# A scan of two hybrid transformer layers: the state's decay on GpSimd, and the pieces between the levels dealt out anew

## The chip, the cores and the metric

The kernel runs on one core of a Trainium2 chip. The metric is the device time of one execution in microseconds, the median of several runs. PE is TensorE, DVE is VectorE, ACT is ScalarE, POOL is GpSimd. All data are float32; every matmul of the program stands as two in the profile, so that counts of matmuls there are twice those of the program.

## What is computed

The reference runs two layers over 768 tokens, 256 of context and 512 latent ones. A layer is a modulated norm, one projection into three groups of heads (latent attention, gated delta rule in both directions, pooling), an output projection and a mixture of experts. The change touches the gated delta rule alone:

```
def gated_delta_chunked(q, k, v, g, beta, s0):
    qc, kc, vc, bc = chunks(q), chunks(k), chunks(v), chunks(beta)
    gc = jnp.cumsum(chunks(g), axis=-1)
    decay = jnp.exp(jnp.where(incl, gc[..., :, None] - gc[..., None, :], -jnp.inf))
    kb = kc * bc[..., None]
    a_low = jnp.where(strict, jnp.einsum('nbhcd,nbhsd->nbhcs', kb, kc) * decay, 0.0)
    tmat = a_low + jnp.eye(C, dtype=f32)
    w = lax.linalg.triangular_solve(tmat, kb * jnp.exp(gc)[..., None], ...)
    u = lax.linalg.triangular_solve(tmat, vc * bc[..., None], ...)
    qk = jnp.einsum('nbhcd,nbhsd->nbhcs', qc, kc) * decay
    qg = qc * jnp.exp(gc)[..., None]
    kd = kc * jnp.exp(g_last[..., None] - gc)[..., None]

    def step(s, inp):
        w_i, u_i, qk_i, qg_i, kd_i, gl_i = inp
        v_new = u_i - jnp.einsum('bhcd,bhde->bhce', w_i, s)
        o = jnp.einsum('bhcd,bhde->bhce', qg_i, s) + jnp.einsum('bhcs,bhse->bhce', qk_i, v_new)
        s = s * jnp.exp(gl_i)[..., None, None] + jnp.einsum('bhcd,bhce->bhde', kd_i, v_new)
        return s, o
```

It is run forward and backward (d = 0 and 1) over the sequence, for four heads of 128 each.

## The kernel before

The kernel is written engine by engine, each engine's instructions in the order of its own code, with semaphores between them. The scan of a layer takes six chunks j of 128 tokens, and in each both directions at once. In layer 0 the chunks lie between 393 and 625 us of the profiled execution, in layer 1 between 1398 and 1592 us.

The triangular matrix of a chunk is inverted by doubling, in levels n = 1 to 5 and a last one. A level has four steps, and this text calls them so:

- **factor n**: PE multiplies the masked matrix with the inverse so far (L880, 16 matmuls of 64x64). It needs mask n, written by POOL (L2611 and L2612).
- **difference n**: DVE writes the eye minus this product into wbuf (L2294, two instructions).
- **update n**: PE multiplies the inverse with the difference (L898, 32 matmuls). It waits for the difference.
- **copies n**: ACT copies the four results out of PSUM (L1794). Factor n + 1 waits for them.

After the levels come two more small products (L988, L1000), which DVE copies into the inverse (L2302).

Everything else of the recurrence is cut into **pieces**, and a table, BETWEEN, deals them out to 13 slots of a chunk. Slot 2n - 1 stands on PE between factor n and update n, slot 2n behind update n. On DVE both slots stand behind difference n and ahead of difference n + 1, so a piece of slot 2n has to be done, on DVE, before difference n + 1 can be written. A piece has one product on PE and its reading on DVE or ACT. For the chunk before: wt and v (the new values), go (the outputs), st (the state's update). For the chunk itself: kv (transposes of keys and values, then multiplied with decays on DVE, L2190, L2191, L2196). For the next chunk: kk (products of keys, six instructions on DVE, L2176 to L2180), qk, and g (the decays):

```
BETWEEN = (
    (("wt", 0), ("wt", 1)), (("v", 0), ("v", 1)), (("go", 0),), (("go", 1),), (("st", 0), ("st", 1)),
    (("g", 0),), (("g", 1),), (), (("kk", 0),), (("kv", 0),), (("kk", 1), ("qk", 0)), (("qk", 1),), (("kv", 1),))
```

Piece g of the next chunk has no product in the scan. ACT issues a DMA for each direction in slot 4 (decay_rows, L1707), which loads the next chunk's rows of summed decays, broadcast over all partitions, 256 KB each; for chunk 1 they are loaded ahead of the scan. DVE waits for the landing (semaphores gr0 and gr1), subtracts (L2163) and writes two small tiles (L2166, L2167). ACT then takes exponentials in slots 6 and 8, and POOL multiplies them (L2590, L2601) for kk and qk.

Piece st of chunks 1 to 4, which is run in chunks 2 to 5, takes four scalar_tensor_tensor a direction (L2214): state times the decay of its head, plus the product in PSUM. In chunk 1 it is two copies (L2211).

POOL's order in a chunk is: masks 2, 3, 4 and 5, the two decays of the next chunk, the copies of the finished inverse (L2681, L2682), masks 0 and 1 of the next chunk, then the queries (L2647).

In layer 0, slots 0 to 11 hold half of a modulation load each besides (L525, in odd slots L509 too), products of PE that have nothing to do with the scan; their weights are streamed by SyncE. Layer 1 has none. In layer 1 chunks 0 and 1 have no outputs, so no go and qk for them. PSUM banks are taken in turn, and a product waits until the bank that it gets has been read.

Of the kernel before, what the change touches and what calls it, by code (L numbers as in the profile page):

```python
# [15 lines left out]
ALU = mybir.AluOpType  # L16
# [3 lines left out]
P = 128  # L20
# [6 lines left out]
CT = CTX // P  # L27
# [9 lines left out]
GH = 4  # L37
# [20 lines left out]
OUT_EARLY = (3, 5)  # L58

BETWEEN = (  # L60
    (("wt", 0), ("wt", 1)), (("v", 0), ("v", 1)), (("go", 0),), (("go", 1),), (("st", 0), ("st", 1)),
    (("g", 0),), (("g", 1),), (), (("kk", 0),), (("kv", 0),), (("kk", 1), ("qk", 0)), (("qk", 1),), (("kv", 1),))
G_SLOTS = (6, 8)


# [65 lines left out]
def build_program(nc, A, out):  # L131
    ctx = ExitStack()
    with ctx:
# [118 lines left out]
        def xt_half(h, n):  # L252
# [82 lines left out]
        NAMES = ["zero", "zrow", "pcol", "par", "mods1", "mods2", "rinv", "sq1", "sqd1", "hx1", "h1", "sq2", "sqd2", "hx2", "h2", "upad", "pool", "sqm",  # L335
                 "abw", "abraw", "abexp", "abln", "gbd", "row1", "rowr", "rowa", "row2", "nm", "pv", "cv1", "qkv", "lsq",
                 "lmul", "egc", "xg", "dex", "eb", "dm", "x0", "xd", "away", "ml", "qg", "osq", "mixd", "rmax",
                 "rexp", "aff", "top", "hrow", "att", "tok", "idx", "gath", "grow", "gr0", "gr1", "cur", "scat", "arow", "S", "dve", "pool_e"]
        FIRST_ALONE = ("zero", "zrow", "scat", "arow")
        sems = [dict((n, sem("%s_%d" % (n, l))) for n in NAMES if l == 0 or n not in FIRST_ALONE) for l in range(DEPTH)]  # L340

# [62 lines left out]
        def between(j, slot):  # L404

            out = []
            for what, d in BETWEEN[slot]:
                i = j + {"wt": -1, "v": -1, "go": -1, "st": -1, "kv": 0}.get(what, 1)
                if 0 <= i < NT:
                    out.append((what, i, d))  # L410
            return out
# [31 lines left out]
        def _(pe):  # L443
# [98 lines left out]
            b = claim("c")  # L542
# [12 lines left out]
            for l in range(DEPTH):  # L555
# [225 lines left out]
                def gdn_piece(what, j, d):  # L781
# [11 lines left out]
                    elif what == "qk" and use_o:  # L793
                        heads(("qk", l, j, d), lambda o, h: pe.matmul(
                            o, lhsT=qkvT[:, GH + h, t], rhs=qkvT[:, h, t], start=True, stop=True))
                    elif what == "kv":
                        if j == 0 and d == 0:
                            pe.wait_ge(s["qkv"], sum(len(qkv_segs(m)) for m in range(12)))
                        heads(("kr", l, j, d), lambda o, h: pe.transpose(o, qkvT[:, GH + h, t], ident[:, :]))
                        heads(("vr", l, j, d), lambda o, h: pe.transpose(o, qkvT[:, 2 * GH + h, t], ident[:, :]))  # L800
                    elif what == "wt":
                        evacuated(pe, ("kr", l, j, d))
# [1094 lines left out]
        def _(dve):  # L1897
# [56 lines left out]
            for l in range(DEPTH):  # L1954
# [190 lines left out]
                def gdn_piece(what, j, d):  # L2145
# [35 lines left out]
                    elif what == "qk" and use_o:  # L2181
# [1 line left out]
                        dve.wait_ge(s["dm"], 2 * (j - j_out) + d + 1)  # L2183
                        x = gE[j % 2][d].rearrange("p h c -> p (h c)")
                        read_out(dve.tensor_tensor(x, b, x, ALU.mult), key)
                    elif what == "kv":
                        key = ("kr", l, j, d)
                        b = product_ready(dve, key).rearrange("p (h c) -> p h c", h=GH)
                        dve.wait_ge(s["dex"], 2 * j + d + 1)
                        dve.tensor_tensor(gK[d], b, bg[:, d, i, :].unsqueeze(2).to_broadcast([P, GH, P]), ALU.mult)  # L2190
                        read_out(dve.tensor_tensor(gKD[d], b, gt4[:, j % 2, d, 0, :].unsqueeze(2).to_broadcast(  # L2191
                            [P, GH, P]), ALU.mult), key)
                        key = ("vr", l, j, d)
                        b = product_ready(dve, key).rearrange("p (h c) -> p h c", h=GH)
                        be = gb[:, 1, i, d * GH:(d + 1) * GH]
                        read_out(dve.tensor_tensor(gV[d], b, be.unsqueeze(2).to_broadcast([P, GH, P]), ALU.mult), key)  # L2196
                    elif what == "v":
                        b = product_ready(dve, key)
                        read_out(dve.tensor_copy(gV[d].rearrange("p h c -> p (h c)"), b), key)
                    elif what == "go" and use_o:  # L2200
                        b = product_ready(dve, key).rearrange("p (h c) -> p h c", h=GH)
                        o = mixT[:, 2:2 + GH, i * P:(i + 1) * P]
                        first = [tile_of(1 - d, x) for x in range(NT)].index(i) > j
                        if first:
                            read_out(dve.tensor_copy(o, b), key)
                        else:
                            read_out(dve.tensor_tensor(o, b, o, ALU.add), key)
                    elif what == "st" and j < NT - 1:
                        b = product_ready(dve, key)
                        if j == 0:  # L2210
                            read_out(dve.tensor_copy(S[:, d, :, :].rearrange("p h c -> p (h c)"), b), key)  # L2211
                        else:
                            for h in range(GH):
                                m = dve.scalar_tensor_tensor(out=S[:, d, h, :], in0=S[:, d, h, :],  # L2214
                                                             scalar=gt4[:, j % 2, d, 1, h:h + 1],
                                                             in1=b[:, h * P:(h + 1) * P], op0=ALU.mult, op1=ALU.add)
                            read_out(m, key)

                def gdn_between(j, slot):

# [240 lines left out]
        def _(pool):  # L2461
# [36 lines left out]
            for l in range(DEPTH):  # L2498
# [136 lines left out]
                def third_mask(j):  # L2635
# [3 lines left out]
                    pool.wait_ge(s["x0"], j + 1)  # L2639
                    masked(2, j)  # L2640

                def queries(j):

                    for d in range(2):
# [15 lines left out]
                for j in range(NT):  # L2660
                    if j:
                        third_mask(j)
                    for n in range(3, LEVELS - 1):
                        mask_read(j, n - 2)
                        masked(n, j)
                    if j + 1 < NT:
                        decays(j + 1)
                    for d in range(2):
# [102 lines left out]
```

## Time and profile before

| | us |
|---|---|
| median of three runs | 1946.55 |
| lowest and highest of them | 1943.83, 1951.18 |
| the profiled execution | 1955.08 |
| its span | 1952.9 |
| PE busy | 1849.4 (95%) |
| DVE busy | 738.4 (38%) |
| ACT busy | 510.5 (26%) |
| POOL busy | 376.3 (19%) |

Busy times are those of the whole span. In the chain of work that ended last PE has 85%, DVE 6%, issue 3%. The two scans are 426 us of the span. An engine's idle time is put down to the engine whose semaphore came last; "issue" is idle time in which the engine waited for nothing that the profile shows. In the rows, a time in brackets is the idle time ahead of an instruction, with what ended it.

### The profile page before, as it was taken

The numbers are of one execution on the slowest core, as the hardware profiler recorded it, in microseconds if no ns is written. First come the engines' busy times: TensorE is split into PE (matmuls) and PEld (weight loads), VectorE is DVE, ScalarE is ACT, GpSimd is POOL, SyncE is SP. The second block draws the span as 40 slices with busy tenths as digits, with TensorE's granted clock in tenths as the row PEclk, the third lists the DMA queues.
The fourth block names the chain that finished last, engine by engine and source line by source line (L and its number), as shares of the span: only waits on it lengthen the run. The fifth ranks groups of instructions, "written<-read, shape, count | busy, mean of one in ns | idle before, by whom it ended". The sixth has DMA issues, their size and how long they took to land.

```text
span 1952.9 us, 41562 instructions
## 1 busy us (share of the span) xinstructions
PE 1849.4 (95%) x17561; PEld 1178.3 (60%) x17561; DVE 738.4 (38%) x1575; ACT 510.5 (26%) x1207; POOL 376.3 (19%) x505
## 2 busy tenths in 40 slices
PE   6999999999999998999999999999888899899998
PEld 4565557777787554665566345557677774455554
DVE  3145334445553234111211515334465632523323
ACT  3211533353333122001100321343533321210010
POOL 1612100144451001310110032200254510100000
PEclk7989999989999998999999999999899999999999
DMA  9410000156555316899998321000300021499996
GB/s 327 130 61 22 22 1 1 47 187 196 176 170 174 107 43 245 301 344 369 359 351 317 118 65 43 22 0 1 99 14 25 13 87 54 178 413 409 411 411 255
DMA packets 139546, 320.67 MB, mean 164 GB/s; under 512 B 10760, under 2 KB 97582, under 8 KB 124046
## 3 DMA queue, kind: packets, MB, share of 16 engines
q1 hardware_dynamic: 127584, 287.20, 39.7%
q0 software_dynamic: 6432, 20.00, 3.7%
q10 hardware_dynamic: 5390, 11.44, 1.7%
q8 instruction: 109, 1.79, 0.4%
q14 instruction: 31, 0.25, 0.0%
HBM read 305.45 MB, written 13.16 MB: 163 GB/s over the span
## 4 chain that ended last, share of the span: by engine, by line
PE 85%; DVE 6%; issue 3%; ACT 2%; DMA 2%; SPq 1%; POOL 0%; ACTq 0%; DVEq 0%; POOLq 0%
PE psum L588 17%; PE psum L1132 11%; PE psum L1034 7%; PE psum L1163 5%; PE psum L708 4%; PE psum L898 3%; PE psum L1141 3%; PE psum L1213 3%; PE psum L525 3%; PE psum L728 2%; PE psum L753 2%; PE psum L880 2%; PE psum L1175 2%; PE psum L791 1%; PE psum L509 1%
## 5 line engine op out<-in xcount | busy, mean ns | idle before, releaser
L588 PE MATMUL psum<-hT,ring 128*128 128x256 f32 (+2 forms) x976 | 337.8, 503 | 4.3 <-ACT hT L1506 3.8
L588 PEld LDWEIGHTS psum<-hT,ring 128*128 128x128 f32 (+1 forms) x976 | 184.4, 192 | 145.3 <-issue 127.6
L1132 PE MATMUL psum<-ring,arena 128*64 128x256 f32 x1536 | 174.8, 384 | 5.8 <-DVE xT L2445 2.1
L1132 PEld LDWEIGHTS psum<-ring,arena 128*64 128x64 f32 x1536 | 110.6, 138 | 67.1 <-issue 16.5
L1034 PE MATMUL psum<-hT,ring 128*128 128x512 f32 (+1 forms) x384 | 139.4, 521 | 0.9 <-DVE xT L2329 0.9
L2416 DVE TENSOR_TENSOR arena<-arena,psum 128x384 f32<-128x384 f32 (+1 forms) x32 | 15.6, 488 | 260.1 <-PE psum L1141 160.9
L1034 PEld LDWEIGHTS psum<-hT,ring 128*128 128x128 f32 x384 | 72.7, 190 | 64.8 <-issue 61.5
L898 PE MATMUL psum<-wbuf,ring 64*64 64x64 f32 x1920 | 78.6, 231 | 28.6 <-DVE wbuf L2294 25.4
L1794 ACT COPY ring<-psum 128x256 f32<-128x256 f32 x240 | 73.6, 383 | 97.6 <-PE psum L898 97.6
L898 PEld LDWEIGHTS psum<-wbuf,ring 64*64 64x64 f32 x1920 | 69.2, 143 | 34.8 <-issue 32.8
L2722 POOL DMA_INDIRECT big<-h_rows_lat,idx x16 | 15.6, 978 | 381.3 <-PE psum L1237 173.6
L2445 DVE SCALAR_TENSOR_TENSOR xT<-psum,modraw,xT 128x512 f32<-128x512 f32 (+1 forms) x136 | 79.7, 622 | 21.1 <-PE psum L1213 14.1
L708 PE MATMUL psum<-hT,ring 128*128 128x256 f32 (+1 forms) x192 | 81.6, 534 | 0.0
L1862 ACT COPY arena<-psum 128x512 f32<-128x512 f32 (+2 forms) x49 | 23.6, 481 | 219.8 <-PE psum L1154 146.6
L898 PE MATMUL psum<-ring,wbuf 64*64 64x64 f32 x1920 | 75.7, 231 | 0.3 <-issue 0.3
L2066 DVE SCALAR_TENSOR_TENSOR big<-psum,cols,big 128x511 f32<-128x511 f32 (+1 forms) x44 | 27.6, 628 | 125.1 <-ACT big L1607 124.1
L1866 ACT ACTIVATE arena<-psum 128x384 f32<-128x384 f32 (+1 forms) x32 | 14.0, 437 | 214.0 <-PE psum L1141 108.6
L1213 PE MATMUL psum<-arena 128*128 128x512 f32 x144 | 65.8, 602 | 4.0 <-DVE arena L2432 2.3
L2294 DVE TENSOR_TENSOR wbuf<-lev,psum 128x256 f32<-128x256 f32 x120 | 45.1, 417 | 57.2 <-PE psum L880 54.2
L2117 DVE TENSOR_REDUCE small<-psum 128x1 f32<-128x512 f32 (+1 forms) x72 | 39.1, 543 | 72.0 <-PE psum L728 70.8
L898 PEld LDWEIGHTS psum<-ring,wbuf 64*64 64x64 f32 x1920 | 65.6, 143 | 0.4 <-issue 0.4
L525 PE MATMUL psum<-ring,scol 128*32 128x256 f32 x768 | 64.5, 419 | 1.1 <-issue 1.1
(347 smaller groups left out, 3417.1 us busy)
## 6 DMA issues: line engine op xcount, KB each, us to landing
ring<-in_moe_w_gate SPq DMA_DIRECT2D x64, 1024.0 KB, 10.3
ring<-in_ada_w SPq DMA_DIRECT2D x48, 1024.0 KB, 5.3
ring<-in_moe_w_up SPq DMA_DIRECT2D x32, 1024.0 KB, 9.5
hT<-in_moe_w_down SPq DMA_DIRECT2D x24, 1024.0 KB, 12.3
ring<-in_w_in SPq DMA_DIRECT2D x20, 1024.0 KB, 6.5
big<-in_moe_w_up SPq DMA_DIRECT2D x16, 1024.0 KB
sz<-in_moe_w_down SPq DMA_DIRECT2D x16, 1024.0 KB
big<-in_moe_w_down SPq DMA_DIRECT2D x16, 1024.0 KB, 14.4
```

Source lines behind the costliest of these rows:

```text
L525: m = pe.matmul(ada[1][r:r + 32, 0:SLOT_COLS], lhsT=scol[:, 2 * k:2 * k + 32], rhs=ada[2][:, k, :], start=half == 0, stop=half == 1)
L588: m = pe.matmul(b[0:c1 - c0, 0:n], lhsT=w[:, k, c0:c1], rhs=hT[:, k, t0:t0 + n], start=k == 0, stop=k == KD - 1)
L708: x = pe.matmul(b[:, 0:n], lhsT=w[:, k, m % 2 * P:(m % 2 + 1) * P], rhs=hT[:, k, t0:t0 + n], start=k == 0, stop=k == KD - 1)
L898: m = pe.matmul(bs[kind][o, i * HALF:(i + 1) * HALF], lhsT=v if transposed else w, rhs=w if transposed else v, start=True, stop=True)
L1034: m = pe.matmul(b[:, 0:x], lhsT=w[:, k, c:c + P], rhs=mixT[:, k, t0:t0 + x], start=k == OUT_REST[0], stop=k == OUT_GDN[-1])
L1132: m = pe.matmul(b[e * CAP_L:(e + 1) * CAP_L, 0:2 * P], lhsT=xs[:, k, e, 0:CAP_L], rhs=w[e][:, 2 * (k - ks[0]) + q, :], start=k == 0, stop= ...
L1141: m = pe.matmul(b[r:r + CAP_C, 2 * P:3 * P], lhsT=xs[:, k, e, CAP_L:CAP], rhs=v[:, 2 * (k % (KD // 2)) + q, f * P:(f + 1) * P], start=k == ...
L1163: m = pe.matmul(ys[c][e * CAP_L:(e + 1) * CAP_L, :], lhsT=hidT[:, q, f * P + e * CAP_L:f * P + (e + 1) * CAP_L], rhs=w[e][:, f, c * 512:(c ...
L1213: m = pe.matmul(b[:, 0:SEQ], lhsT=ylat[:, k * P:(k + 1) * P], rhs=Sl[:, :], start=True, stop=True)
L1794: read_out(act.copy(gXC[j % 2][:, d, w:w + GH, :].rearrange("p h c -> p (h c)"), b), key)
L2294: read_out(dve.tensor_tensor(gW[:, :, h0:h0 + 2, :], eyes, b, ALU.subtract), key)
L2445: read_out(dve.scalar_tensor_tensor(out=x, in0=b[:, 0:n], scalar=mods_of[l][:, 5 * KD + k, 1 - g:2 - g], in1=x, op0=ALU.mult, op1=ALU.add) ...
```

## The change

The state's decay leaves DVE. POOL multiplies the state with the decays as soon as the outputs of the chunk (or, where there are none, its new values) have been formed from it, behind mask 3 and ahead of mask 4 (decay_state); DVE waits for this (a new semaphore, sdec) and then only adds the product. Piece kv becomes two, kr for the keys and vr for the values. And the table deals the pieces out otherwise: the second st goes from slot 4 to 5, the g pieces from 5 and 6 to 4 and 5, the first transposes from 9 to 6 and 7, the second kk from 10 to 9.

```
 BETWEEN = (
-    (("wt", 0), ("wt", 1)), (("v", 0), ("v", 1)), (("go", 0),), (("go", 1),), (("st", 0), ("st", 1)),
-    (("g", 0),), (("g", 1),), (), (("kk", 0),), (("kv", 0),), (("kk", 1), ("qk", 0)), (("qk", 1),), (("kv", 1),))
+    (("wt", 0), ("wt", 1)), (("v", 0), ("v", 1)), (("go", 0),), (("go", 1),), (("st", 0), ("g", 0)),
+    (("st", 1), ("g", 1)), (("kr", 0),), (("vr", 0),), (("kk", 0),), (("kk", 1),), (("qk", 0),), (("qk", 1),),
+    (("kr", 1), ("vr", 1)))
...
# DVE, piece st
                         else:
-                            for h in range(GH):
-                                m = dve.scalar_tensor_tensor(out=S[:, d, h, :], in0=S[:, d, h, :],
-                                                             scalar=gt4[:, j % 2, d, 1, h:h + 1],
-                                                             in1=b[:, h * P:(h + 1) * P], op0=ALU.mult, op1=ALU.add)
-                            read_out(m, key)
+                            dve.wait_ge(s["sdec"], 2 * (j - 1) + d + 1)
+                            x = S[:, d, :, :].rearrange("p h c -> p (h c)")
+                            read_out(dve.tensor_tensor(x, x, b, ALU.add), key)
...
# POOL
+                def decay_state(j):
+
+                    for d in range(2):
+                        if need_ctx or tile_of(d, j) >= CT:
+                            product_ready(pool, ("go", l, j, d))
+                        else:
+                            product_ready(pool, ("v", l, j, d))
+                        x = S[:, d, :, :]
+                        pool.tensor_tensor(x, x, gt4[:, j % 2, d, 1, :].unsqueeze(2).to_broadcast([P, GH, P]), ALU.mult
+                                           ).then_inc(s["sdec"], 1)
+
...
                     for n in range(3, LEVELS - 1):
                         mask_read(j, n - 2)
                         masked(n, j)
+                        if n == 3 and j >= 2:
+                            decay_state(j - 1)
```

The lines of the changed kernel are one or two further on from L59, and on DVE one less behind the state's update: factor n is L882, difference n L2293, update n L900, and the first instruction of piece g L2165.

VectorE in chunk 2 of layer 0, from the second output to the difference of level 4, before. The rows with wbuf are differences 3 and 4, L2163 to L2167 are the g pieces:

```order
L2207 TENSOR_TENSOR hT<-psum,hT 128x4x128
L2214 SCALAR_TENSOR_TENSOR arena<-arena,small,psum 128x128 x8
L2294 TENSOR_TENSOR wbuf<-lev,psum 128x2x128 x2
L2163 TENSOR_TENSOR arena<-arena,small 128x512
L2166 TENSOR_TENSOR small<-arena,small 128x4
L2167 COPY small<-arena 128x4
L2163 TENSOR_TENSOR arena<-arena,small 128x512
L2166 TENSOR_TENSOR small<-arena,small 128x4
L2167 COPY small<-arena 128x4
L2294 TENSOR_TENSOR wbuf<-lev,psum 128x2x128 x2
```

The same place on VectorE now; L2216 is the state's add, L2165 to L2169 are the g pieces, L2191 and L2192 the two multiplies of the keys:

```order
L2208 TENSOR_TENSOR hT<-psum,hT 128x4x128
L2216 TENSOR_TENSOR arena<-arena,psum 128x512
L2165 TENSOR_TENSOR arena<-arena,small 128x512
L2168 TENSOR_TENSOR small<-arena,small 128x4
L2169 COPY small<-arena 128x4
L2293 TENSOR_TENSOR wbuf<-lev,psum 128x2x128 x2
L2216 TENSOR_TENSOR arena<-arena,psum 128x512
L2165 TENSOR_TENSOR arena<-arena,small 128x512
L2168 TENSOR_TENSOR small<-arena,small 128x4
L2169 COPY small<-arena 128x4
L2191 TENSOR_TENSOR arena<-psum,small 128x512
L2192 TENSOR_TENSOR arena<-psum,small 128x512
```

The first g piece has moved ahead of difference 3, the second state update behind it, and the multiplies of the keys ahead of difference 4.

TensorE at the same place before, from the last rows of update 2 to the first of update 3 (L833 the state's products, L525 and L509 the modulation, L880 factor 3, L898 updates):

```order
L898 MATMUL psum<-wbuf,ring 64x64 x2
L833 MATMUL psum<-arena 128x128 x8
L525 MATMUL psum<-ring,scol 32x256 x4
L880 MATMUL psum<-ring,mlaw 64x64 x16
L525 MATMUL psum<-ring,scol 32x256 x4
L509 MATMUL psum<-iota,dT 128x2 x2
L898 MATMUL psum<-wbuf,ring 64x64 x2
```

And now (L835 the state's products, L526 and L510 the modulation, L882 factor 3, L900 updates):

```order
L900 MATMUL psum<-wbuf,ring 64x64 x2
L835 MATMUL psum<-arena 128x128 x4
L526 MATMUL psum<-ring,scol 32x256 x4
L882 MATMUL psum<-ring,mlaw 64x64 x16
L835 MATMUL psum<-arena 128x128 x4
L526 MATMUL psum<-ring,scol 32x256 x4
L510 MATMUL psum<-iota,dT 128x2 x2
L900 MATMUL psum<-wbuf,ring 64x64 x2
```

Half of the state's products has moved from ahead of factor 3 to behind it; between the two updates stands the same work.

## Rows read from the trace of the kernel before

**Rows 1.** Windows of chunks: length, busy of five engines, PEclk, DMA share, GB/s.

```profile
460.98:500.71 39.73, 39.08 (x809) 31.53 (x809) 21.13 (x53) 13.54 (x44) 18.29 (x24) 1.00 0.54 176
...
1489.05:1522.52 33.47, 29.15 (x688) 26.50 (x688) 20.99 (x53) 10.95 (x32) 18.19 (x23) 1.00 0.07 19
1522.52:1557.83 35.31, 31.45 (x688) 28.60 (x688) 21.00 (x53) 11.05 (x32) 18.20 (x23) 0.90 0.07 18
```

**Rows 2.** Waits of PE, 430 to 580 us: total us, times, longest.

```profile
PE psum L898 <- issue: 1.3, 3, 0.6
```

**Rows 3.** Waits of PE, 1429.6 to 1558 us.

```profile
PE psum L898 <- DVE wbuf L2294: 16.8, 14, 1.6
```

**Rows 4.** Timeline of DVE, chunk 3 of layer 1: start, us, instruction.

```profile
1504.41 2.16 DVE L2214 SCALAR_TENSOR_TENSOR arena<-arena,small,psum 128x128 f32<-128x128 f32 x8 [1.49 <-PE psum L833]
1506.49 0.75 DVE L2294 TENSOR_TENSOR wbuf<-lev,psum 128x256 f32<-128x256 f32 x2
...
1513.05 0.42 DVE L2176 TENSOR_TENSOR dT<-psum,arena 64x256 f32<-64x256 f32 x1 [2.50 <-PE psum L791]
...
1515.32 0.75 DVE L2294 TENSOR_TENSOR wbuf<-lev,psum 128x256 f32<-128x256 f32 x2
```

**Rows 5.** Instructions by line: count, shortest, median, longest ns.

```profile
L2207 DVE TENSOR_TENSOR hT<-psum,hT x10: 691/692/693, 473.0 to 1598.8; 128x512 f32<-128x512 f32 x10
L2590 POOL TENSOR_TENSOR arena<-arena,small x18: 1038/1039/1041, 446.3 to 1548.8; 128x512 f32<-128x512 f32 x18
```

**Rows 6.** Waits of POOL, 430 to 580 us.

```profile
POOL mlaw L2611 <- PE psum L880: 48.6, 8, 7.2
```

**Rows 7.** Timeline of DVE, chunks 1, 2 and 3 of layer 0, piece g.

```profile
443.33 0.69 DVE L2163 TENSOR_TENSOR arena<-arena,small 128x512 f32<-128x512 f32 x1 [0.98 <-DMA arena<-decay_rows]
...
483.26 0.69 DVE L2163 TENSOR_TENSOR arena<-arena,small 128x512 f32<-128x512 f32 x1 [0.95 <-DMA arena<-decay_rows]
...
524.18 0.69 DVE L2163 TENSOR_TENSOR arena<-arena,small 128x512 f32<-128x512 f32 x1 [2.14 <-DMA arena<-decay_rows]
...
524.93 0.69 DVE L2163 TENSOR_TENSOR arena<-arena,small 128x512 f32<-128x512 f32 x1
```

**Rows 8.** Timeline of PE, layer 1: update 3 of chunk 3, factor 1 of chunk 4.

```profile
1507.38 0.27 PE L898 MATMUL psum<-wbuf,ring 64*64 64x64 f32 x2 [1.49 <-DVE wbuf L2294]
...
1525.52 0.29 PE L880 MATMUL psum<-ring,mlaw 64*64 64x64 f32 x4 [0.19 <-DVE ring L2234]
```

**Rows 9.** Timeline of PE, layer 0: start of update 3 in chunks 1, 2, 3.

```profile
442.60 0.27 PE L898 MATMUL psum<-wbuf,ring 64*64 64x64 f32 x2
...
482.56 0.27 PE L898 MATMUL psum<-wbuf,ring 64*64 64x64 f32 x2
...
522.29 0.27 PE L898 MATMUL psum<-wbuf,ring 64*64 64x64 f32 x2
```

**Rows 10.** Loads of decay rows (L1707), chunks 1 to 4: layer 0, then layer 1.

```profile
DMA to landing us min/median/max: 4.8/5.1/6.3
...
DMA to landing us min/median/max: 3.1/3.7/4.2
```

**Rows 11.** Timeline of ACT, chunk 3 of layer 1: the first load's issue.

```profile
1503.39 0.33 ACTq L1707 DMA_DIRECT2D arena<-decay_rows  x1
```

**Rows 12.** PE behind long waits, and windows behind them (columns as rows 1).

```profile
401.11 1.08 PE L880 MATMUL psum<-ring,mlaw 64*64 64x64 f32 x32 [2.10 <-ACT ring L1794]
...
402.59:412.83 10.24, 10.24 (x194) 8.10 (x191) 3.26 (x10) 5.61 (x18) 2.71 (x3) 0.50 0.62 193
...
1312.98 0.30 PE L939 MATMUL psum<-ident,arena 128*128 128x128 f32 x1 [2.47 <-ACT arena L1758]
...
1314.00:1317.30 3.30, 3.30 (x6) 1.44 (x5) 0.51 (x2) 1.37 (x5) 0.00 (x0) 0.50 0.00 0
...
1693.48 0.29 PE L1107 MATMUL psum<-ident,small 16*128 16x16 f32 x2 [2.31 <-DVE small L2370]
...
1693.50:1697.00 3.50, 3.50 (x10) 1.80 (x11) 0.83 (x5) 0.00 (x0) 1.07 (x1) 1.00 0.12 14
```

More of the change, by code:

```diff
@@ L337, in build_program @@
                  "lmul", "egc", "xg", "dex", "eb", "dm", "x0", "xd", "away", "ml", "qg", "osq", "mixd", "rmax",
-                 "rexp", "aff", "top", "hrow", "att", "tok", "idx", "gath", "grow", "gr0", "gr1", "cur", "scat", "arow", "S", "dve", "pool_e"]
+                 "rexp", "aff", "top", "hrow", "att", "tok", "idx", "gath", "sdec", "grow", "gr0", "gr1", "cur", "scat", "arow", "S", "dve", "pool_e"]
         FIRST_ALONE = ("zero", "zrow", "scat", "arow")
@@ L407, in between @@
             for what, d in BETWEEN[slot]:
-                i = j + {"wt": -1, "v": -1, "go": -1, "st": -1, "kv": 0}.get(what, 1)
+                i = j + {"wt": -1, "v": -1, "go": -1, "st": -1, "kr": 0, "vr": 0}.get(what, 1)
                 if 0 <= i < NT:
@@ L795, in gdn_piece @@
                             o, lhsT=qkvT[:, GH + h, t], rhs=qkvT[:, h, t], start=True, stop=True))
-                    elif what == "kv":
+                    elif what == "kr":
                         if j == 0 and d == 0:
@@ L799, in gdn_piece @@
                         heads(("kr", l, j, d), lambda o, h: pe.transpose(o, qkvT[:, GH + h, t], ident[:, :]))
+                    elif what == "vr":
                         heads(("vr", l, j, d), lambda o, h: pe.transpose(o, qkvT[:, 2 * GH + h, t], ident[:, :]))
@@ L2185, in gdn_piece @@
                         read_out(dve.tensor_tensor(x, b, x, ALU.mult), key)
-                    elif what == "kv":
-                        key = ("kr", l, j, d)
+                    elif what == "kr":
                         b = product_ready(dve, key).rearrange("p (h c) -> p h c", h=GH)
@@ L2192, in gdn_piece @@
                             [P, GH, P]), ALU.mult), key)
-                        key = ("vr", l, j, d)
+                    elif what == "vr":
                         b = product_ready(dve, key).rearrange("p (h c) -> p h c", h=GH)
```

## The prediction, before the changed kernel ran

> **What bounds the kernel now.** I read the page's busy shares, then the scan chunk by chunk, then PE's waits there, and last the single instructions around those waits. PE bounds the scan in both layers, but not in the same way. A middle chunk of layer 0 takes 39.73 us, one of layer 1 33.47 us [rows 1]; the difference is the modulation products, which stand in the even and odd slots of layer 0 alone. From 430 to 580 us, four chunks of layer 0, PE waited for no other engine: its only idle time is put down to its own issue, 3.1 us in three groups of which the largest is shown [rows 2]. So in layer 0 nothing that VectorE, ScalarE or GpSimd saves can shorten a chunk, and whatever makes PE wait lengthens it in full. In the four like chunks of layer 1 PE waited 16.8 us, in 14 waits, for the difference that VectorE writes (L2294) ahead of an update (L898) [rows 3]. There VectorE's order decides.
>
> **The state's decay.** In chunks 2 to 5 of both layers, eight scalar_tensor_tensor of 0.34 us become two adds. The eight take 2.16 us as they stand [rows 4]. An add of 128x512 from PSUM and SBUF takes 0.69 us [rows 5], so two take 1.4 us and VectorE saves 0.8 us a chunk. GpSimd gets two multiplies of the kind of L2590, same shape and a broadcast second operand, 1.04 us each [rows 5]. They wait for the two output products (slots 2 and 3), and masks 4 and 5 and the next chunk's decays are queued behind them. GpSimd waits at the masks today, 48.6 us in eight waits of layer 0, the longest 7.2 us [rows 6]. The second multiply can end about 1.1 us after the second output product, in slot 4, and mask 4 right behind it, where factor 4 comes only in level 4. The cost is 0. Were that cover gone, each late microsecond of mask 4 would be one of PE.
>
> **The decay rows, the large term.** PE's pieces only change places with each other, so its work is the same. On VectorE, piece g of direction 0 moves from behind difference 3 to ahead of it, as the order shows. Its first instruction (L2163 now) waits for the load of the decay rows, and ScalarE's issue of that load (L1707) stays in slot 4. In layer 0 VectorE waits for it already: it starts at 443.33, 483.26 and 524.18 us, each time when the load has landed [rows 7]. Today that wait hides, because PE needs nothing from VectorE until difference 4. After the change difference 3 is queued behind it, with the second state add and the other g piece, and PE waits for difference 3.
> From the start of L2163, 0.75 us pass until the next wide instruction (524.18 to 524.93 [rows 7]). From the start of a difference to its update it is 0.89 us (1506.49 [rows 4] to 1507.38 [rows 8]). So update 3 starts 1.64 us after the landing: 444.97, 484.90 and 525.82 us, against 442.60, 482.56 and 522.29 now [rows 9]. That is 2.37, 2.34 and 3.53 us, and chunk 4 reads like chunk 2. The term is **+10.6 us**. The second state product and the modulation products do not cover it: they stand ahead of update 3 before and after, and are in its time already. Chunk 0 is free of it, since its rows are loaded before the scan, and chunk 5 has no g piece.
> The landing took 4.8 to 6.3 us from issue in layer 0, 3.1 to 4.2 in layer 1 [rows 10]. At 4.8 in all four chunks the term would be 9.4 us, at 6.3 it would be 15.
> In layer 1 the same wait costs less, since update 3 waits for VectorE anyway. Issue plus 3.1 to 3.7 us (the lower end and the median) plus 1.64 is, for chunk 3's issue at 1503.39 [rows 11], 1508.1 to 1508.7 against 1507.38 [rows 8]: 0.7 to 1.3 us, and 3.0 to 5.3 for the four chunks. I take **+4.9 us**, near the upper end, since chunk 1, with two copies in place of the eight instructions, has less to wait for today.
> The Trainium skill, "DMA: Bandwidth & Descriptors", section "Rules for kernel authors", says to issue a transfer early, compute, and wait for it late; by that rule this wait moves the wrong way, and the trace agrees.
>
> **The transposes and key products in new places.** In layer 0 they are work of PE that moves, at 0. In layer 1 two things happen behind update 3. The two key multiplies of direction 0 (1.2 us) now stand ahead of difference 4, so update 4 comes about 0.5 us later after update 3 than now. The second key product's six instructions (2.2 us, as the first's from 1513.05) come where the transposes' three stood, right behind difference 5 (1515.32 [rows 4]); PE does that product while it waits there, and the last masks of the chunk start sooner. Walked through chunk 3, the way from update 3 to the next chunk's first factor goes from 18.1 us (1507.38 to 1525.52 [rows 8]) to 17.6. So four chunks give -2.0 (-4 to +1, as each walked wait may be a few tenths off). Chunk 0 gives -0.4 by the same end. In chunk 5 there is no g piece, difference 3 no longer stands behind 2.16 us of state work but behind one add, and 1.4 us less there, of which 0.2 is given back at difference 4, make -1.2. Layer 1 in all: 4.9 - 2.0 - 0.4 - 1.2 = **+1.3 us** (-2 to +4).
>
> **What the new waits give back or cost besides.** Of PE's 3.1 us of issue gaps in layer 0, those right behind update 3 may run out in the shadow of the wait: 0 to -3.1, I take **-1.4**. The granted clock is the other side. In layer 0's chunk 0 PE waited 2.10 us, until 401.11, and from 402.59 the granted clock was 0.50 (1.2 GHz) for 10.24 us; in layer 1 it was 0.50 right after a wait of 2.47 us, and after one of 2.31 us it stayed at 1.00 (2.4 GHz) [rows 12]. The four new waits of layer 0 are 2.3 to 3.5 us. What a fall costs has two ends: 1.8 us in a chunk where PE waits a good deal (35.31 against 33.47 us, clock 0.90 [rows 1]), and 5.1 us, half of 10.24, where PE works throughout. I take two falls of four, at 2.5 us, nearer to the row that shows a price: **+5.0** (0 to 20).
>
> **Sum.** 10.6 + 1.3 - 1.4 + 5.0 = +15.5 us. The profiled execution took 1955.08 us, 1952.9 of it span and 2.2 around it; it would take 1970.6. It lies 8.5 us above the median of the runs, 1946.55. On the median the forecast is **1962.0 us**, 0.8% slower.
>
> **Rivals.**
> A. *Waits as worked out, clock kept and issue gaps swallowed.* 10.6 - 3.1 + 1.3 = +8.8, and 9.4 - 3.1 - 2 = +4.3 where all loads land early: near 1953. For it: one of three waits over 2 us left the clock at 1.00. Against: it needs all four spared.
> B. *Every wait drops the clock.* 10.6 + 1.3 + four falls at 4 us + two more in layer 1 at 1.8: +31.5, near 1978. For it: two of three waits did, and the new ones are as long. Against: the wait of 2.31 us.
> The Trainium skill, "TensorE: Matmul & The Clock Gate", section "Part 1: The HAM clock gate", says that the throttled state is the default and activity releases it; by that rule B is what long waits of PE lead to, and the trace agrees in two cases of three.
> C. *Not slower: the rows come in time.* The place is the wait of the first g instruction. Chunk 2's landing, 4.8 us after its issue, makes update 3 2.34 us late, so the wait is free in layer 0 from a landing at 2.46 us downward. At 2.46 layer 1 has 1503.39 + 2.46 + 1.64 = 1507.5, 0.1 us late in each of four chunks: 0.4 - 3.6 = -3.2 us, near 1943. For it: layer 1's loads land at 3.1 us at best. Against: eight landings of layer 0 at 4.8 and more, with the modulation's weights on the same 16 engines.
> The Trainium skill, "DMA: Bandwidth & Descriptors", section "Anatomy of one DMA — SWDGE (gpsimd) path", fits a DMA by 2.0 us and its bytes over 436 GB/s, an estimate of 2.6 us for 256 KB; by that C would be the outcome, and the trace disagrees, with 3.1 at the least [rows 10].
> D. *GpSimd comes late.* If the multiplies held mask 4 back beyond factor 4, all eight chunks would pay; at 2 us each it is +16 on the forecast, near 1978. Idle times of up to 7.2 us at the masks speak against it.
>
> **How the numbers follow.** My forecast 0.52, A 0.20, B 0.18, C 0.06, D 0.04. Half a per cent, 9.7 us, is about what a measurement of this kernel can tell from no change. A is within it, and half of C, which needs a gain in the clock besides to pass it. So faster 0.03, same 0.23, slower 0.74. The range leaves out C and the far end of B: from +4 (A's low end) to +30, that is 1950 to 1976.
>
> **What would show it.** Right: the first g instruction waits for the decay rows in chunks 1 to 4 of both layers, and in layer 0 update 3 waits for the difference by 2.3 us and more, where it waited for nothing; the eight scalar_tensor_tensor are two adds of 0.69; GpSimd's multiplies take 1.04 each and no factor waits for masks. In layer 1 update 4 waits more and update 5 no more than before; chunk 5 is shorter by about a microsecond. Clock: falls in layer 0's chunks 1 to 4 where there was none. Wrong: rows that land before VectorE asks for them, or chunks of layer 0 under 40 us.

## The result, and the profile after

The changed kernel takes **1969.12 us** (1968.74 to 1970.87), the kernel before 1945.64 (1943.83 to 1951.18): a ratio of 1.0112, interval 1.0091 to 1.0133. It is 1.1% slower, 23.5 us. The forecast was 1962.0, with a range of 1950 to 1976. The profiled execution has a span of 1966.8 us and a time of 1968.94. Two executions of one version below, at granted clocks of 0.66 and 0.82, took 2646.8 and 2215.0 us and are left out of its time and ratio.

The busy shares and the chain of the page of after. DVE is 5.2 us less busy than before and POOL 17.5 us more, as intended; new in the chain is the load of the decay rows.

```profile
PE 1854.6 (94%) x17561; PEld 1179.1 (60%) x17561; DVE 733.2 (37%) x1527; ACT 511.5 (26%) x1207; POOL 393.8 (20%) x521
...
PE 82%; DVE 5%; ACT 4%; DMA 3%; issue 3%; POOL 2%; SPq 1%; ACTq 0%; POOLq 0%; DVEq 0%
```

Lines have moved: factor is L882 now, update L900, difference L2293, the first g instruction L2165, the state's add L2216, the load's issue L1709. First the windows of chunks 1 to 4 of layer 0 in after (length, busy of PE, PEld, DVE, ACT and POOL, PEclk, DMA share, GB/s), which answer to the first of [rows 1]:

```profile
420.54:459.71 39.17, 36.90 (x777) 28.93 (x776) 20.33 (x47) 13.79 (x44) 18.35 (x24) 0.96 0.54 177
459.71:502.37 42.66, 40.44 (x809) 31.99 (x808) 20.44 (x47) 13.67 (x44) 20.12 (x26) 0.96 0.50 163
502.37:547.43 45.06, 41.63 (x809) 33.11 (x808) 20.43 (x47) 13.87 (x44) 20.41 (x27) 0.92 0.48 154
547.43:589.14 41.71, 38.92 (x809) 31.32 (x809) 20.25 (x47) 13.68 (x44) 20.17 (x26) 1.00 0.51 167
sum 168.60, PE 157.88 PEld 125.35 DVE 81.45 ACT 55.00 POOL 79.05; mean PE 39.47 PEld 31.34 DVE 20.36 ACT 13.75 POOL 19.76
```

These four chunks took 155.72 us before, with 152.57 of PE busy. PE's waits in them, where before there was nothing but its own issue [rows 2]:

```profile
PE psum L900 <- DVE wbuf L2293: 10.1, 4, 3.2
```

And this is what DVE waits for ahead of difference 3, in chunks 1 to 4 (start, us, instruction, idle before it and its releaser), as in [rows 7]; chunk 2 stands with the rest of the way to the difference:

```profile
439.45 0.69 DVE L2165 TENSOR_TENSOR arena<-arena,small 128x512 f32<-128x512 f32 x1 [3.29 <-DMA arena<-decay_rows]
...
482.14 0.69 DVE L2165 TENSOR_TENSOR arena<-arena,small 128x512 f32<-128x512 f32 x1 [3.24 <-DMA arena<-decay_rows]
482.75 0.15 DVE L2168 TENSOR_TENSOR small<-arena,small 128x4 f32<-128x4 f32 x1
482.82 0.16 DVE L2169 COPY small<-arena 128x4 f32<-128x4 f32 x1
482.89 0.75 DVE L2293 TENSOR_TENSOR wbuf<-lev,psum 128x256 f32<-128x256 f32 x2
...
525.79 0.69 DVE L2165 TENSOR_TENSOR arena<-arena,small 128x512 f32<-128x512 f32 x1 [4.23 <-DMA arena<-decay_rows]
...
570.08 0.69 DVE L2165 TENSOR_TENSOR arena<-arena,small 128x512 f32<-128x512 f32 x1 [3.46 <-DMA arena<-decay_rows]
```

Update 3 of the same four chunks on PE, as in [rows 9]:

```profile
441.09 0.37 PE L900 MATMUL psum<-wbuf,ring 64*64 64x64 f32 x2 [2.27 <-DVE wbuf L2293]
...
483.79 0.27 PE L900 MATMUL psum<-wbuf,ring 64*64 64x64 f32 x2 [2.23 <-DVE wbuf L2293]
...
527.43 0.37 PE L900 MATMUL psum<-wbuf,ring 64*64 64x64 f32 x2 [3.21 <-DVE wbuf L2293]
...
571.72 0.27 PE L900 MATMUL psum<-wbuf,ring 64*64 64x64 f32 x2 [2.44 <-DVE wbuf L2293]
```

Each update 3 starts 1.64 us after L2165 (483.79 - 482.14 is 1.65), and L2165 starts when the rows have landed. The loads took as long as before, in layer 0 and then in layer 1, to compare with [rows 10]:

```profile
DMA to landing us min/median/max: 4.9/5.3/6.2
...
DMA to landing us min/median/max: 3.1/3.6/5.2
```

At these waits the granted clock fell to half (0.50) in three chunks of layer 0, in the windows from 440.80, 485.20 and 526.20 us, but not in chunk 4 (the fourth row). In chunks 1 and 3 it fell while PE still waited, in chunk 2 1.4 us after update 3 had started. The last row is chunk 3 of layer 1.

```profile
440.80:444.20 3.40, 3.11 (x72) 2.69 (x76) 1.54 (x6) 1.69 (x5) 0.00 (x0) 0.51 0.76 259
485.20:488.60 3.40, 3.40 (x48) 1.98 (x45) 2.04 (x4) 2.22 (x7) 1.04 (x1) 0.50 0.25 84
526.20:533.00 6.80, 5.57 (x111) 4.22 (x112) 4.16 (x13) 2.96 (x8) 1.04 (x1) 0.50 0.39 135
571.50:575.00 3.50, 3.28 (x112) 2.60 (x112) 2.92 (x8) 2.50 (x8) 0.00 (x0) 1.00 0.68 237
...
1522.90:1526.30 3.40, 3.40 (x87) 2.83 (x77) 1.86 (x5) 2.76 (x8) 0.00 (x0) 0.50 0.02 5
```

Layer 1's chunks 1 to 4, to compare with the last two of [rows 1]:

```profile
1440.90:1471.02 30.12, 23.71 (x641) 20.96 (x640) 18.45 (x44) 10.97 (x32) 15.29 (x21) 1.00 0.07 20
1471.02:1503.65 32.63, 27.03 (x656) 23.88 (x657) 18.90 (x45) 11.07 (x32) 20.19 (x25) 0.95 0.07 19
1503.65:1538.43 34.78, 30.45 (x688) 27.34 (x688) 20.10 (x47) 11.06 (x32) 20.26 (x25) 0.95 0.05 18
1538.43:1573.71 35.28, 30.29 (x688) 27.23 (x689) 20.12 (x47) 11.07 (x32) 20.28 (x25) 0.95 0.05 18
sum 132.81, PE 111.49 PEld 99.41 DVE 77.57 ACT 44.16 POOL 76.03; mean PE 27.87 PEld 24.85 DVE 19.39 ACT 11.04 POOL 19.01
```

And chunk 3 there, updates 3, 4 and 5 on PE (they started at 1507.38, 1510.69 and 1516.22 before, with waits of 1.49, 0.93 and 1.56):

```profile
1522.45 0.27 PE L900 MATMUL psum<-wbuf,ring 64*64 64x64 f32 x2 [2.04 <-DVE wbuf L2293]
1527.29 0.27 PE L900 MATMUL psum<-wbuf,ring 64*64 64x64 f32 x2 [0.44 <-DVE wbuf L2293]
1532.76 0.24 PE L900 MATMUL psum<-wbuf,ring 64*64 64x64 f32 x1 [1.50 <-DVE wbuf L2293]
```

The new instructions cost what similar ones had shown [rows 5]: GpSimd's multiply (L2649) 1.04 us, VectorE's add (L2216) 0.69.

```profile
L2649 POOL TENSOR_TENSOR arena<-arena,small x16: 1039/1041/1042, 471.8 to 1586.7; 128x512 f32<-128x512 f32 x16
...
L2216 DVE TENSOR_TENSOR arena<-arena,psum x16: 681/687/689, 478.2 to 1590.5; 128x512 f32<-128x512 f32 x16
```

### The profile page after: what moved, and what is told of

It reads as the page before. It is cut to its first block, busy times and chain, and to the rows that moved or that the text cites. A ratio compares the mean times of both kernels' runs of the same rounds, so it can differ in the third digit from the quotient of the medians.

```text
span 1966.8 us, 41546 instructions
## 1 busy us (share of the span) xinstructions
PE 1854.6 (94%) x17561; PEld 1179.1 (60%) x17561; DVE 733.2 (37%) x1527; ACT 511.5 (26%) x1207; POOL 393.8 (20%) x521
## 4 chain that ended last, share of the span: by engine, by line
PE 82%; DVE 5%; ACT 4%; DMA 3%; issue 3%; POOL 2%; SPq 1%; ACTq 0%; POOLq 0%; DVEq 0%
PE psum L589 17%; PE psum L1134 11%; PE psum L1036 7%; PE psum L1165 5%; PE psum L709 4%; PE psum L1143 3%; PE psum L1215 3%; PE psum L900 3%; PE psum L526 2%; PE psum L754 2%; PE psum L729 2%; DMA arena<-decay_rows 2%; PE psum L1177 2%; PE psum L882 1%; PE psum L510 1%
## 5 line engine op out<-in xcount | busy, mean ns | idle before, releaser
L900 PE MATMUL psum<-wbuf,ring 64*64 64x64 f32 x1920 | 78.2, 233 | 41.2 <-DVE wbuf L2293 37.5
L900 PEld LDWEIGHTS psum<-wbuf,ring 64*64 64x64 f32 x1920 | 69.5, 145 | 45.1 <-issue 43.4
L900 PE MATMUL psum<-ring,wbuf 64*64 64x64 f32 x1920 | 76.1, 234 | 0.0
L900 PEld LDWEIGHTS psum<-ring,wbuf 64*64 64x64 f32 x1920 | 66.6, 145 | 0.0
L526 PE MATMUL psum<-ring,scol 128*32 128x256 f32 x768 | 64.9, 426 | 0.0
L2293 DVE TENSOR_TENSOR wbuf<-lev,psum 128x256 f32<-128x256 f32 x120 | 45.0, 417 | 42.5 <-PE psum L882 39.7
```

The costliest lines, as they stand in the source:

```text
L526: m = pe.matmul(ada[1][r:r + 32, 0:SLOT_COLS], lhsT=scol[:, 2 * k:2 * k + 32], rhs=ada[2][:, k, :], start=half == 0, stop=half == 1)
L900: m = pe.matmul(bs[kind][o, i * HALF:(i + 1) * HALF], lhsT=v if transposed else w, rhs=w if transposed else v, start=True, stop=True)
L2293: read_out(dve.tensor_tensor(gW[:, :, h0:h0 + 2, :], eyes, b, ALU.subtract), key)
```

## The experiments

**The theory ("rows late"):** the loss comes from the wait for the decay rows that now stands ahead of difference 3, and from the clock behind it. **The rivals:** the decay on GpSimd costs it; the new deal of transposes and products does; or the g instructions cost time ahead of the difference wherever the rows are.

### Which part of the change

Four kernels, each with one part of the change or without one. The kernel before beside them: 1949.2 us, 29 runs from 1943.5 to 1959.5.

*The g pieces alone, in the kernel before.*

```
-    ... (("go", 1),), (("st", 0), ("st", 1)),
-    (("g", 0),), (("g", 1),), (), (("kk", 0),), ...
+    ... (("go", 1),), (("st", 0), ("g", 0)),
+    (("st", 1), ("g", 1)), (), (), (("kk", 0),), ...
```

> The kernel before with one part of the change alone: in the table between the levels the first g piece goes to slot 4 ahead of difference 3, and the second state product and g piece to slot 5. Decay and transposes stay as before. Theory 'rows late' (the wait for the decay rows stands ahead of difference 3): in layer 0 update 3 starts 1.64 us after the landing, +10.6 us in chunks 1 to 4, with two to four falls of the granted clock, and +3 to +5 in layer 1: 1960 to 1968 us against 1945.6, nearly all of the change's +23.5. Rivals 'decay' and 'deal' (the loss lies in another part): under 1953.

Measured: 1968.15 us, ratio 1.0101 (1.0080 to 1.0123). Moving these pieces alone carries the loss, as far as the intervals can tell. Its waits of PE in layer 0's chunks 1 to 4, and the sum of the windows of these chunks:

```profile
PE psum L898 <- DVE wbuf L2294: 9.7, 4, 3.2
...
sum 166.12, PE 155.19 PEld 123.57 DVE 83.50 ACT 54.74 POOL 72.88; mean PE 38.80 PEld 30.89 DVE 20.88 ACT 13.68 POOL 18.22
```

*The decay alone, in the kernel before.*

```
-    for h in range(GH): m = dve.scalar_tensor_tensor(out=S[:, d, h, :], ...)
+    dve.wait_ge(s["sdec"], ...); dve.tensor_tensor(x, x, b, ALU.add)
+    (GpSimd: decay_state(j - 1) behind mask 3, as in the change)
```

> The kernel before with the state's decay on GpSimd and VectorE's adds of 0.69 us, and nothing else of the change. Theory 'rows late': no wait in layer 0, in layer 1 difference 3 up to 0.8 us earlier in each of four chunks and 1.4 in the last: 1941 to 1946 us. Rival 'decay' (the handing over of the state between the engines, or masks 4 and 5 behind the multiplies, costs time): 1950 or more, with waits of PE at factor 4 for the masks.

Measured: 1948.75 us, 0.9990 (0.9974 to 1.0005).

*The transposes and products alone*: the changed table from slot 7 on, with g in slots 5 and 6 and the key transpose of direction 0 behind the second g.

```
-    (("st", 0), ("g", 0)), (("st", 1), ("g", 1)), (("kr", 0),), (("vr", 0),), ...
+    (("st", 0), ("st", 1)), (("g", 0),), (("g", 1), ("kr", 0)), (("vr", 0),), ...
     (and VectorE decays the state as before)
```

> The kernel before with the key and value transposes as four pieces and the key and query products in their new slots, g and the state products where they were, VectorE still decaying the state. Theory 'rows late': 0 in layer 0, -2 to +3 in layer 1: 1942 to 1949 us. Rival 'deal' (PE loses by the new places): 1952 or more.

Measured: 1951.35 us, 1.0002 (0.9985 to 1.0020). The ranges in microseconds that I expected start from 1945.6 for the kernel before, which took 1949.2 beside these runs; by the ratios neither part shows a cost, and the decay alone gains at most 0.3%.

*The changed kernel with g put back*: the same table, decay on GpSimd.

> The changed kernel with the g pieces and the second state product back in their old slots 5, 6 and 4; decay on GpSimd and the new deal of transposes and products stay. Theory 'rows late': the waits for the difference in layer 0 are gone and the clock there is 1.00 again, layer 1 is 0 to 6 us shorter than before: 1939 to 1947 us. Rivals 'decay' and 'deal': it keeps most of the loss, 1955 or more.

Measured: 1952.74 us, 1.0012 (0.9997 to 1.0026). The loss is gone, and so are the waits of layer 0, but the gain that I expected is not in the time, though layer 1's four chunks take 125.29 us in its profile, against 128.55 in a second profile of before (below).

Both rivals of a part fall: neither the decay nor the deal, alone or together, makes a difference to the whole time beyond the 0.15 to 0.18% that these runs can tell.

### What makes the wait, and what it costs

The kernel before beside the next four: 1946.47 us, 19 runs. First the changed kernel once more:

> The changed kernel once more, as the measure for the three runs beside it: 1966 to 1971 us, with a wait of PE for the difference of 2.2 us and more at update 3 in each of chunks 1 to 4 of layer 0. The number of falls of the granted clock there may differ from the first profile (three), since the run with g alone had two.

Measured: 1968.4 us, 1.0103 (1.0080 to 1.0126). The falls of the clock in layer 0's chunks stand in the same three chunks; in layer 1 all four middle chunks have one, where the first profile had three.

*The rows issued in slot 3*, all else as changed.

```
-    if slot == 4 and 1 <= j < NT - 1:
+    if slot == 3 and 1 <= j < NT - 1:
         for d in range(2):
             decay_rows(j + 1, d)
```

> The changed kernel, with ScalarE issuing both loads of the decay rows in slot 3 in place of slot 4, behind the output products that last read their buffers; VectorE's order is the changed one. Theory 'rows late' (the landing is what VectorE waits for): the first load leaves some 5 us earlier, lands before VectorE asks for it, the waits of layer 0 go and the clock stays, layer 1 is 4 us or more shorter than with the change: 1946 to 1953 us. Rival 'order' (four instructions ahead of difference 3 are the cost by themselves, wherever the rows are): update 3 stays 1.6 us late in each chunk of layer 0, 1960 or more.

Measured: **1943.85 us**, 0.9984 (0.9970 to 0.9998). One number, the slot of two loads, is worth 24.5 us. VectorE has the changed order and no longer waits at L2165 (first lines, chunk 2 of layer 0). Behind them stand this run's sums for the middle chunks of layer 0, then of layer 1:

```profile
473.93 0.69 DVE L2216 TENSOR_TENSOR arena<-arena,psum 128x512 f32<-128x512 f32 x1 [2.60 <-PE psum L835]
474.54 0.68 DVE L2165 TENSOR_TENSOR arena<-arena,small 128x512 f32<-128x512 f32 x1
...
475.28 0.75 DVE L2293 TENSOR_TENSOR wbuf<-lev,psum 128x256 f32<-128x256 f32 x2
```

```profile
sum 154.79, PE 153.23 PEld 121.89 DVE 80.98 ACT 54.89 POOL 78.94; mean PE 38.31 PEld 30.47 DVE 20.24 ACT 13.72 POOL 19.73
...
sum 125.68, PE 108.16 PEld 96.89 DVE 79.17 ACT 43.80 POOL 77.83; mean PE 27.04 PEld 24.22 DVE 19.79 ACT 10.95 POOL 19.46
```

So the order as such costs nothing in layer 0, where PE waits for no difference; rival "order" falls. The time came out below the 1946 to 1953 us that I expected. The Trainium skill, "DMA: Bandwidth & Descriptors", section "Rules for kernel authors", has it as issue early and wait late; here the wait stayed where the change put it, and an earlier issue alone gave the time back.

*Idle products in the wait.*

```
         if slot < 2 * ADA_CHUNK: ada_load(slot % 2)
+        if slot == 5 and 1 <= j < NT - 1:
+            stay_warm(2)
```

> The changed kernel, with three idle products of PE (128x512, 0.59 us each, into a free bank that nobody reads) at the end of slot 5 in chunks 1 to 4 of layer 0, so that PE works through most of the new wait. The waits stay. Theory 'the clock is a cost of its own': the granted clock is 1.00 in these chunks and the kernel is 3 to 6 us shorter than the changed one: 1963 to 1966 us. Rival 'clock free' (half-clock stretches there cost nothing, or come at any rate): within 1 us of the changed kernel or longer.

The kernel that ran had two products and not the three of the text above. Each stands as two instructions in the profile, and the four take 1.96 us in chunk 2, of a wait of 2.23. Measured: 1960.75 us, 1.0072 (1.0053 to 1.0091), 7.7 us under the changed kernel beside it, where 3 to 6 were expected. In layer 0's chunks 1 to 4 the granted clock is 1.00:

```profile
418.70:457.37 38.67, 37.47 (x781) 28.40 (x780) 20.24 (x47) 13.75 (x44) 18.25 (x24) 1.00 0.54 179
457.37:498.44 41.07, 40.77 (x814) 31.85 (x813) 20.23 (x47) 13.65 (x44) 20.16 (x26) 1.00 0.52 169
498.44:540.42 41.98, 40.77 (x814) 31.85 (x813) 20.23 (x47) 13.65 (x44) 20.24 (x27) 1.00 0.50 164
540.42:581.39 40.97, 40.77 (x813) 31.84 (x812) 20.22 (x47) 13.65 (x44) 20.24 (x27) 1.00 0.52 169
sum 162.69, PE 159.79 PEld 123.93 DVE 80.91 ACT 54.70 POOL 78.88; mean PE 39.95 PEld 30.98 DVE 20.23 ACT 13.68 POOL 19.72
```

The chunks take 162.69 us against 168.60, with the landing waited for as before (VectorE waits 13.6 us for the rows in these chunks, and 14.2 in the changed kernel). So 5.9 us of the loss in layer 0 is the clock, and the rest, 7.3 of 13.2 us, the wait itself less what it hides. Where the other 1.8 us of the gain come from was not looked into.

*The rows early in layer 0 alone* (`slot == (4 if l else 3)`). The kernel before beside this and the last version: 1947.08 us, 23 runs.

> The changed kernel with both loads issued in slot 3 in layer 0 alone; layer 1 issues them in slot 4 as the change does. It parts the cost between the layers. Issued early in both layers the kernel took 1943.9 us, issued late in both 1968.4. The profiles put 13 to 14 us of that into layer 0's chunks 1 to 4 and 7 to 9 into layer 1's: this run should take 1951 to 1954 us. If layer 1's share is the 3.0 to 5.3 us of the prediction's bounds, 1947 to 1949.

Measured: 1950.5 us (the median of ten runs), 1.0021 (1.0005 to 1.0037). By the ratios, layer 0's rows cost 0.82%, 16 us (1.0103 to 1.0021), and layer 1's 0.37%, 7 us (1.0021 to 0.9984), each give or take 4 to 5 us by the intervals.

### The kernel before again

> The kernel before once more, for a second profile of it: the first profiled execution lay 8.5 us above the median of its runs. If its excess stood outside the four middle chunks of layer 0, these take 155 to 157 us here too, and the last of layer 1's middle chunks takes some 33 us where no half-clock stretch falls into it.

Measured: 1945.06 us, span 1942.9. The middle chunks of layer 0, then of layer 1:

```profile
sum 155.41, PE 152.16 PEld 122.02 DVE 83.99 ACT 54.71 POOL 72.88; mean PE 38.04 PEld 30.50 DVE 21.00 ACT 13.68 POOL 18.22
...
sum 128.55, PE 110.22 PEld 99.48 DVE 79.94 ACT 43.95 POOL 70.82; mean PE 27.55 PEld 24.87 DVE 19.99 ACT 10.99 POOL 17.71
```

They take what they took in the first profile, so that one's excess lay elsewhere. The last of layer 1's middle chunks took 35.31 us here too, with a half-clock stretch in it both times. That fall belongs to the kernel, and I had taken it for the run's.

### A faster version

*Decay on GpSimd and the new deal kept, rows early, both g pieces behind difference 3.*

```
-    ... (("st", 0), ("g", 0)),
-    (("st", 1), ("g", 1)), (("kr", 0),), (("vr", 0),), (("kk", 0),), ...
+    ... (("st", 0),),
+    (("st", 1), ("g", 0)), (("g", 1),), (("kr", 0), ("vr", 0)), (("kk", 0),), ...
```

> A version made from what was learnt: decay on GpSimd, rows issued in slot 3, only the first state product in slot 4, the second and both g pieces behind difference 3, the transposes of direction 0 both in slot 7 behind difference 4, the rest as in the change. Theory 'rows late': nothing new waits in layer 0; in layer 1 difference 3 follows one add of 0.69 us and not 2.16 us of state work, so update 3 comes some 1.3 us earlier in each of five chunks: 0.3 to 0.4% under before, 1938 to 1944 where before takes 1946 to 1949. Rival (VectorE's work only piles up ahead of difference 4 and 5): no faster than the run with g back.

Measured: **1938.12 us**, 0.9954 (0.9937 to 0.9970), faster than both kernels. Layer 1's four middle chunks and PE's waits in them (16.7 us in 14 waits in the second profile of before):

```profile
sum 119.05, PE 109.02 PEld 98.00 DVE 77.53 ACT 43.83 POOL 76.43; mean PE 27.25 PEld 24.50 DVE 19.38 ACT 10.96 POOL 19.11
...
PE psum L900 <- DVE wbuf L2293: 7.8, 6, 1.5
```

*The same with the rows issued in slot 4.*

> The faster version with the loads issued in slot 4 as before. Theory 'order': with both g pieces behind difference 3 and the second state add, the landing is hidden in layer 0 as it was before the change, and in layer 1 rows land at about the time VectorE asks: within 3 us of the version with early loads (1936 to 1941). Rival 'early loads are what helps': 1944 or more.

Measured: 1940.48 us, 0.9962 (0.9945 to 0.9979). Behind difference 3 the landing is covered, whichever slot issues the load: in layer 0 VectorE waits for the rows again, 5.5 us in five waits, but PE for nothing other than its own issue. The rival of this run falls.

## Why the prediction was right, and where it was not

| Term | Forecast | Measured |
|---|---|---|
| Layer 0, update 3 late | +10.6 | 10.1 of waits |
| Layer 0, issue gaps hidden | -1.4 | -2.5 |
| Layer 0, clock | +5.0 | +5.3 of PE busy (5.9 by the idle products) |
| Layer 1, decay rows, four chunks | +4.9 | +7.1: 3.6 of waits, 3.3 of PE busy |
| Layer 1, deal and adds, four chunks | -2.0 | -3.3, some 1.8 of it clock |
| Layer 1, chunk 5 | -1.2 | -2.4 |
| Layer 0, chunk 5 | 0 | +3.9 |

The measured issue gaps are PE's idle time outside its waits for VectorE: PE was idle 168.60 - 157.88 = 10.7 us, 10.1 of it in the waits, against 3.15 before. Layer 1's 7.1 is after's sum less that of the run with the rows early (132.81 - 125.68); its -3.3 is the run with g put back less the second profile of before (125.29 - 128.55).

**The wait in layer 0: right.** L2165 waits in all four chunks, and update 3 starts 1.64 us behind it each time. The waits come to 10.1 us where 10.6 was forecast. Chunk 1 takes 39.17 us, under the 40 that the prediction names as a sign of being wrong; it took 36.39 before, so this sign was badly put for that chunk, and the wait is there.

**The clock in layer 0: right in sum by luck, wrong in its parts.** I took two falls at 2.5 us. There were three, at 1.35, 1.36 and 2.53 us of PE busy (36.90, 40.44 and 41.63 against 35.55, 39.08 and 39.10). The Trainium skill, "TensorE: Matmul & The Clock Gate", section "Part 1: The HAM clock gate", holds the throttled state to be the default that activity releases; the run with idle products agrees, its clock stayed at 1.00 through these chunks.

**GpSimd at 0: right.** PE waits for no mask in layer 0, and for 1.3 us in layer 1 as before; the decay alone is at 0.9990. Nor did it gain: in the run with g put back, it and the deal together take 3.3 us out of layer 1's middle chunks, but layer 0's chunk 5 is longer by as much (below).

**Layer 1: the step that missed.** Update 3 came where the working had it: the load issued at 1517.71 landed at 1520.80, and update 3 started 1.65 us later. What was mis-sized is the clock. I priced no fall in layer 1 outside rival B, but three of its four chunks have one, around the start of update 3. PE waits 19.5 us for VectorE in these chunks, against 15.9 with the rows early, which is 3.6 where the term had 4.9; and PE is busy 111.49 us against 108.16, which is 3.3 where the term had nothing.

The clock is also most of why update 4 comes 4.84 us after update 3 and not the 3.31 of before. With the rows early, the same order on VectorE and a clock of 1.00 in chunk 3, it comes 3.87 us after (1505.28 to 1509.15): 0.56 more than before, where I had put 0.5. The other 1.0 us comes only with the half-clock stretch, in which the key transposes of direction 0 take 1.11 us against 0.66. One sign failed: update 4 was to wait more, but it waits 0.44 us against 0.93 before, and 0.91 with the rows early. Update 5 waits no more than before, as said.

The gains of layer 1 hold some clock too. The last middle chunk of before has a half-clock stretch and takes 35.31 us against 33.48 for the one ahead of it; with g put back there is none. That is 1.8 of the -3.3, and leaves about -1.5 for the deal and the adds. Chunk 5 has such a stretch before and none in after, so its -2.4 is not the adds alone. With the rows early there is one again, and from the start of chunk 1 to the first value product behind chunk 5 the rows cost 5.0 us and not 7.1 (163.94 against 158.94 us), or 6.8 by the second profile of the change (165.72).

**Layer 0's chunk 5: not foreseen.** Up to the first value product behind it, it takes 43.51 us (from 589.14) against 39.57 in the second profile of before (from 573.01). In after, PE stops in an update there for 2.3 us that the profile puts down to its own issue, where the longest such stop was 1.2 before, and a half-clock stretch follows (first the wait between 621 and 626 us, then the window):

```profile
PE psum L900 <- issue: 2.3, 1, 2.3
```

```profile
625.20:632.00 6.80, 6.80 (x47) 5.86 (x45) 2.73 (x5) 1.08 (x5) 1.26 (x4) 0.50 0.48 158
```

Every profile of a kernel that has both the decay on GpSimd and the new deal shows a half-clock stretch in that chunk, the runs with rows early and with g put back too; those with one part alone show none, though their longest stops are of 1.3 to 2.0 us. With both parts the chunk takes 41.3 to 43.5 us, with one part or none 39.4 to 39.7. Why the two together bring it was not tried and stays open. In the run with g put back it is 43.15 us, 3.6 more than in the second profile of before, which takes back the 3.3 gained in layer 1's middle chunks; that this is why the run was no faster is the likeliest reading, from one profile of each.

**The base, and what the sum lacked.** The change cost 23.5 us where the sum had 15.5. Against the execution that was profiled the sum gave 1970.6 us, and 1968.94 came out; but that closeness is luck. The first profile of before took longer in places that the change does not touch. Between after and the second profile of before, which took 1945.06, lie 23.9 us of span: 13.2 in layer 0's middle chunks, 3.9 in its chunk 5, 4.3 in layer 1's middle chunks, -2.4 in its chunk 5 (it starts 26.4 us later and its first value product comes 24.0 us later), and 4.9 elsewhere, of which 2.9 lie ahead of layer 0's chunk 1, where half-clock stretches differ from run to run. Layer 1's chunk 0, forecast 0.4 us shorter, is 37.75 us against 38.45 and 36.87 in the two profiles of before, so nothing can be said of it.

**The rivals.** A, clock kept, fell in both layers. B had the mechanism right that I took too lightly: six of the eight new waits dropped the clock (seven in the second profile), at a third to two thirds of its price; the result lies 7 us above the forecast and 9 below B. C did not happen, but the run with the rows early is C brought about: 1943.85 us, where C was worked out as 1943; that it comes so close is in part luck, as what layer 0's chunk 5 costs (43.35 us in that run) is not in C. The 2.6 us that the prediction estimates beside C lie above the 2.46 that C asks for, so by them C would not quite have been the outcome; and they are worked out for GpSimd's path, while ScalarE issues these loads. D fell.

## What to carry to other kernels

When a step is moved on an in-order engine, move its waits with it in mind: ask of each what it waited for already and what is now queued behind it. A wait that showed as 1 to 2 us of VectorE's idle time and cost nothing became the largest term as soon as a bottleneck's input stood behind it. If such a step must stand early, issue its load earlier; here that was one number, and worth more than the rest of the change.
Price the clock on every stage in which the bottleneck gets a new wait, not only on the one where it had none.

## What was not expected of the hardware

- The length of a wait alone did not tell whether the clock fell. In after it did at waits of 2.04 (layer 1), 2.23 and 2.27 us, and not at 2.44 us in layer 0's chunk 4 or 2.60 us in layer 1's chunk 1. In the second profile layer 0's chunk 4 kept it again, at 2.71 us, and layer 1's chunk 1 lost it at 2.01.
- Loads issued a slot earlier also landed sooner after their issue: in layer 0 3.3, 3.7 and 4.7 us (least, median, most) in the run with the rows early, against 4.9, 5.3 and 6.2 in after.
- Idle products paid for themselves: work of PE that nobody reads made the kernel 7.7 us faster than the same kernel without it; 5.9 of these lie in the four chunks whose clock it kept at 1.00.
